# Two attention mixers: where the value product and the normalisation stand in the order of the tiles

## The edit

In a step of the loop the value product of tile x-2 now stands between S(x+2) and T(x), in place of the product of tile x-1 at the end of the step. The normalisation of a group stands behind T(x), so that VectorE comes to it after the copy of the turned P. The way of the finished group into the heads' tensor starts one step later in both mixers.

```diff
         def turned(x):
             tile = tl[x] if x < N else None
-            og = group_at(x - 6) if l == 0 else None
+            og = group_at(x - 7) if l == 0 else None
             if tile or og:
                 steps.append(("T", l, X + x, x, tile, og))
 
         def product(x):
             if 0 <= x < N:
                 steps.append(("PV", l, X + x, x, tl[x]))
-                if x % 4 == 3:
-                    steps.append(("norm", l, X + x - 3, G + x // 4))
+
+        def normed(x):
+            if 0 <= x < N and x % 4 == 3:
+                steps.append(("norm", l, X + x - 3, G + x // 4))
...
         for x in range(N + 7):
             scores(x + LEAD)
+            product(x - 2)
             turned(x)
-            done = group_at(x - 5) if l == 1 else None
+            normed(x - 2)
+            done = group_at(x - 6) if l == 1 else None
             if done:
                 steps.append(("oT",) + done)
...
             exponentials(x + LEAD)
-            product(x - 1)
             if x % 2:
                 affine("pool")
```

## The computation

```python
# mixer 0: neighbourhood attention, 16 heads of 64
s_win = q_r @ k_r + bias               # 8 x 32 keys around a block of 16 columns
s_ctx = q_r @ kc                       # 256 context keys
p = softmax(concat([s_win, s_ctx]))
o = p_win @ v_r + p_ctx @ vc
# mixer 1: windowed attention, blocks of 128 tokens, 16 heads on 4 kv heads
s_win = where(valid, q_b @ k_b, NEG)   # three blocks of 128 keys
p = softmax(concat([s_win, s_ctx, sink]))[..., :-1]
o = p_win @ v_b + p_ctx @ vc
...
h = layer_norm(ALPHA * h + gate * (o @ w_o), g, b)
```

## The kernel as it stood

| | value |
|---|---|
| time, median of 3 runs | 3375.11 us |
| profiled execution, its own time | 3374.45 us |
| its span on the slowest core | 3372.9 us |
| TensorE busy | 3108.7 us (92%) |
| VectorE busy | 1550.2 us (46%) |
| ScalarE busy | 1308.6 us (39%) |
| L1260, filler projection of mixer 0, TensorE | 144.6 us for 640 matmuls |
| L1348, turning of P, TensorE | 232.3 us for 2528 matmuls |
| L1108, row maxima, VectorE | 421.9 us for 544 |
| L957, exponentials, ScalarE | 412.8 us for 544 |

### Its profile

How to read it: one execution, slowest core, us unless ns; L and a number is a source line. 1 busy time by engine, 2 the same in 40 slices (tenths; PEclk the granted TensorE clock), 3 DMA queues, 4 the chain that set the end, 5 groups by cost and what they waited for, 6 DMA issues and landing times.

```text
span 3372.9 us, 62238 instructions; the slowest of 8 cores (3357.7 to 3372.9 us)
## 1 busy us (share of the span) xinstructions
PE 3108.7 (92%) x22456; PEld 1744.8 (52%) x22456; DVE 1550.2 (46%) x2765; ACT 1308.6 (39%) x2610; POOL 648.4 (19%) x1315
## 2 busy tenths in 40 slices
PE   2999998889999899999999999999788889999997
PEld 1555554577677644555544554555566664444443
DVE  2223214577777873232146222227577777422126
ACT  1110113366656654301144310125477786420126
POOL 4000001453222232000003000002553322200000
PEclk8999998999999999999999999999999999999998
DMA  8330521233233213214311323230211101321302
GB/s 192 61 55 9 91 51 28 42 58 55 47 66 55 43 23 64 47 19 76 55 24 32 63 35 56 45 54 1 41 32 25 32 13 30 63 37 22 58 10 100
DMA packets 107627, 161.07 MB, mean 48 GB/s; under 512 B 64448, under 2 KB 64704, under 8 KB 106688
## 3 DMA queue, kind: packets, MB, share of 16 engines
q0 software_dynamic: 42144, 126.50, 22.2%
q1 hardware_dynamic: 65184, 30.59, 3.4%
HBM read 262.55 MB, written 8.39 MB: 80 GB/s over the span
## 4 chain that ended last, share of the span: by engine, by line
PE 82%; DVE 5%; issue 5%; ACT 4%; DMA 3%; SPq 1%; POOL 1%; DVEq 0%; ACTq 0%; POOLq 0%
PE psum L1174 39%; PE psum L1223 19%; PE psum L1260 3%; PE psum L1230 3%; ACT work L957 3%; PE psum L1348 3%; PE psum L1391 2%; PE psum L1267 2%; DVE nm L1108 2%; PE psum L1286 1%; PE psum L1244 1%; PE psum L1245 1%; PE psum L1318 1%; DMA ring<-w_mod 1%; PE psum L1322 1%
## 5 line engine op out<-in xcount | busy, mean ns | idle before, releaser
L1174 PE MATMUL psum<-uT,ring 128*128 128x512 bf16 (+1 forms) x6688 | 1352.8, 364 | 42.1 <-DVE arena L1036 23.2
L1174 PEld LDWEIGHTS psum<-uT,ring 128*128 128x128 bf16 x6688 | 652.5, 98 | 731.2 <-issue 65.2
L879 ACT ACTIVATE arena<-psum 128x512 f32<-128x512 f32 (+1 forms) x418 | 235.4, 563 | 1369.3 <-PE psum L1174 1368.1
L1036 DVE TENSOR_TENSOR arena<-psum,arena 128x512 bf16<-128x512 f32 (+1 forms) x418 | 271.4, 649 | 1054.6 <-ACT arena L879 1054.6
L1223 PE MATMUL psum<-arena,ring 128*128 128x512 bf16 (+1 forms) x3344 | 691.6, 363 | 9.6 <-DMA ring<-ffn_w_out 9.6
L1223 PEld LDWEIGHTS psum<-arena,ring 128*128 128x128 bf16 x3344 | 327.5, 98 | 352.0 <-issue 13.2
L1108 DVE TENSOR_REDUCE nm<-psum 128x1 f32<-128x641 f32 (+3 forms) x544 | 421.9, 776 | 184.5 <-PE psum L1323 115.1
L957 ACT ACTIVATE work<-psum,nm 128x641 bf16<-128x641 f32 (+3 forms) x544 | 412.8, 759 | 151.9 <-DVE nm L1108 146.8
L1053 DVE SCALAR_TENSOR_TENSOR hT<-psum,raw,hT 128x512 f32<-128x512 f32 (+1 forms) x376 | 266.9, 710 | 429.1 <-PE psum L1223 390.3
L837 POOL TENSOR_SCALAR uT<-hT,Acol,raw 128x512 bf16<-128x512 f32 (+1 forms) x202 | 190.9, 954 | 492.9 <-DVE hT L1077 489.4
L1348 PE MATMUL psum<-cst,work 128*128 128x128 bf16 x2528 | 232.3, 220 | 0.5 <-ACT work L957 0.2
(11 more groups left out here) (104 smaller groups left out, 2863.7 us busy)
## 6 DMA issues: line engine op xcount, KB each, us to landing
ring<-ffn_w_in POOLq DMA_DIRECT2D x88, 512.0 KB, 8.6
ring<-w_mod POOLq DMA_DIRECT2D x72, 512.0 KB, 7.1
ring<-ffn_w_out POOLq DMA_DIRECT2D x40, 512.0 KB, 5.6
hT<-xT SPq DMA_DIRECT2D x4, 2048.0 KB, 14.6
outT<-hT SPq DMA_DIRECT2D x16, 512.0 KB, 3.3
ring<-na_w_qk POOLq DMA_DIRECT2D x8, 512.0 KB, 5.2
arena<-ring SPq DMA_DIRECT2D x256, 16.0 KB, 1.8
work<-ring SPq DMA_DIRECT2D x256, 16.0 KB, 1.8
```

Of the source, the lines that this page charges most:

```text
L879: e.activation(out=sa[:, n_av % 2, 0:n], in_=banks[n_av % 2][:, 0:n], func=AF.Silu).then_inc(s_sa, 1)
L1036: e.tensor_tensor(out=gT[:, jl, off:off + n], in0=banks[2 + n_av % 2][:, 0:n], in1=sa[:, n_av % 2, 0:n], op=ALU.mult).then_inc(s_g, 1)
L1174: m = e.matmul(banks[bank][:, 0:w], lhsT=of(kc), rhs=uT[:, kc, off:off + w], start=(kc == 0), stop=(kc == KC - 1))
```

## Expected

It took mixer 1 to be bound by a loop through two score buffers with no engine saturated, mixer 0 by TensorE. 3375 + 26 + 28 + 10 = 3439 us were summed; forecast 3438 us, range 3378 to 3485.

## Timing with the edit

The kernel now needs 3.2% more time.

The changed kernel takes 3481.24 us (median), the kernel before 3374.72 us beside it: ratio 1.0316, 95% interval 1.0292 to 1.0339. It is slower by 3.2%, some 106 us. The profiled execution took 3479.99 us with a span of 3478.4 us.

The account below looks back on a forecast made before the run.

Parts of the forecast that it names:

- The product between scores and turning delays ScalarE's copy: Mixer 1: ScalarE's copy and the exponential come up to 0.3 us later on every even tile; 26 us over 64 groups.
- The normalisation ends 2.9 us after the scores: Mixer 0: TensorE waits some 0.5 us for the normalisation in 72 groups; 33 us, 28 us in the sum.
- In mixer 1 the longer wait for the normalisation costs 10 us: Mixer 1, mostly without a filler: the wait for the normalisation, 23.8 us in the stretch, grows rather than goes; 10 us.
- the two terms of mixer 1: Mixer 1: the later copy and exponential, 26 us, and the longer wait for the normalisation, 10 us.
- The other side: Both mixers: waits at the product vanish, scores keep their pace; about 3335 us, the strongest case against the forecast.

## Review

### Why the prediction was right in its direction and short in its size

The main cause: the change puts the normalisation of a group of four behind one more maximum and one more copy on VectorE, while the next group's first product still waits for it and now has the turning of P behind it on TensorE. With the normalisation put back ahead of the copy alone the kernel took 3421.8 us instead of 3481.2; with the last product of each group and its normalisation back in their old places, while the three other products stayed moved, it took 3380.8 us (one execution); with the finished group's way out (into the heads' tensor) at its old steps too, 3366.5 and 3368.4 us, against 3374 to 3378 for the kernel before. TensorE's waits say the same: with the three other products moved alone, the product waits under 2 us for the normalisation in the whole kernel, in the changed kernel 64.4 us in mixer 0 and 34.3 us in mixer 1. The clock accounts for little: its mean granted value on the profiled core was 0.982 before and 0.977 after, and TensorE's busy time over the whole kernel rose by 4.8 us, of 106 lost. In steps from 3481 us: 59 us for the copy in front of the normalisation, 41 us for the scores and maximum in front of the last product and its normalisation (which were moved together and are not parted), and some 13 us for the way out one step later, less some 8 us that the other three products gain. The 13 us are the difference of one execution to two, 9 us of them in mixer 0 by the traces; the cores that kept a granted clock of 0.98 in the other executions agree (at most 3374 to 3379 us against 3364 to 3366). Their cause was not looked into.

Forecast were 3438 us and a range of 3378 to 3485; measured 3481.2 us lies just inside it. 64 us of loss were summed, 106 came. The likeliest outcome was put at within 2% (0.53), the one that came, slower by over 2%, at 0.44.

- "The product between scores and turning delays ScalarE's copy by up to 0.3 us and the exponential with it, 26 us, all in mixer 1." This term was too large. The three products of each group, which include every one ahead of a ScalarE copy in mixer 1, cost 7.6 us there net (390.3 against 382.7 us from first to last scores), and the kernel as a whole gained. Five matmuls of 64 columns hold TensorE for 0.15 us, not for the 0.31 us of their rows: in the changed kernel the turning starts at 2600.68 behind a product that starts at 2600.53, with a listed length of 0.30 us. ScalarE's copy starts 1.17 us after the scores where it was 1.02 us. So the delay is there but half as long. The 7.6 us are net of the product's wait for the normalisation, which goes away when the three products alone are moved.
- "The normalisation ends 2.9 us after the scores, TensorE is there after 2.4 us: 0.5 us in each of mixer 0's 72 groups, 33 us, net 28 us." The mechanism was right and TensorE's 2.4 us too; the size was half: mixer 0 lost 57.8 us, 0.8 us a group. The mis-sized term is the normalisation itself. Mixer 0's takes 0.86 us (two instructions over 64 partitions), and the single 0.42 us was mixer 1's. In the trace the next product starts 3.34 us after the scores, and the wait is 0.90 us. TensorE's total wait for the normalisation in mixer 0 rose by 41 us, its wait for the exponential by 14 us. The sum has slips too: 0.5 us in 72 groups are 36 us, not 33, and only 5 us were taken off for today's wait, where the trace before has 23.2 us in mixer 0. With that taken off, this term would have been some 13 us.
- "In mixer 1 the longer wait for the normalisation costs 10 us." This step had the path wrong. Between before and after the wait did grow little (30.0 to 34.3 us), but it did not simply grow: the move of the three other products empties it (under 1 us with them moved alone), and the late normalisation brings it back in full. So the late fourth product and normalisation cost mixer 1 some 39 us (429.0 against 390.3 us), not 10. The scores' longer wait for the exponential (41.1 to 77.2 us) is not part of this, as it is 77.0 us with the three products moved alone. The wait now also stands ahead of the turning, and ScalarE's copies in mixer 1 waited 81.8 us for the turning where it had been 5.9 us. With the turning put ahead of the product and a third buffer, mixer 1 takes 394 us though VectorE's order is unchanged: so much of the cost hangs on the order behind the wait or on the third buffer, which that run did not part.
- By luck the two terms of mixer 1 come out close together: 26 and 10 us were summed and 46.3 us came, but as some 8 and 39 us.
- "The other side: the waits at the product vanish and 3335 us come out." They do vanish where only the three products are moved (53.2 us to under 2 us), and that gains 8 us, not 40. In mixer 1 they came back as waits for the exponential (41.1 to 77.0 us). In the change itself the premise did not hold, as the normalisation moved too.

### What to carry to other kernels

In engines that work through a list in order, look at what stands behind a wait: with the turning that feeds another engine put ahead of the waiting product, and a third buffer, 67 of the 106 us came back, though the normalisation was still behind maximum and copy. When a step is moved, follow its last instance in the group as well as the usual one; here three moves of four were free or better, and the fourth dragged the normalisation behind 0.82 us of maximum and 0.48 us of copy. A wait that disappears from one line is not gained until the engine behind it in the loop has moved too: 53 us of waits removed gained 8 us. And a wait that is as long after a change as before can hide two effects; here one part of the change emptied it and the other filled it again, which only a run with one part alone showed.

### What the runs showed of the hardware

- A product of five matmuls of 64 columns is listed at 0.30 us, and the next group of matmuls starts 0.15 us after it started (2600.53 and 2600.68 in the changed kernel).
- The normalisation over 64 partitions and 256 columns takes 422 ns, that over 128 partitions and 256 columns 425 ns: two halves cost twice the whole.
- The kernel before with the normalisation alone made late (3611.7 us) had a granted clock of 0.90 over mixer 1, where the kernel before has 1.00 and the changed kernel 0.97. In a stretch of mixer 0, right behind a wait of 1.94 us for the normalisation, two scores matmuls start 0.32 us apart (999.58 and 999.90), in the changed kernel 0.16 us (1000.16 and 1000.32): the lower of the two clock levels, 1.2 against 2.4 GHz. So waits can cost more than their length, as the work behind them may run at the lower level; over its two mixers TensorE's busy time was some 58 us longer.
